# Moving the sums of squares of a query/key normalisation from VectorE to GpSimd in a decoder layer on eight cores

**Profiler page.** How to read it: one execution, slowest core, us unless ns; L and a number is a source line. 1 busy time by engine, 2 the same in 40 slices (tenths; PEclk the granted TensorE clock), 3 DMA queues, 4 the chain that set the end, 5 groups by cost and what they waited for, 6 DMA issues and landing times. The chain is left out here.

```text
span 519.3 us, 9599 instructions; the slowest of 8 cores (516.1 to 519.3 us)
## 1 busy us (share of the span) xinstructions
PE 495.8 (95%) x3667; PEld 466.7 (90%) x3667; DVE 311.8 (60%) x608; ACT 250.7 (48%) x472; POOL 131.6 (25%) x260
## 2 busy tenths in 40 slices
PE   7979999989999899999998999999999999999996
PEld 7878998989999899989998798898899899899985
DVE  2587758586446773477857655465655555555553
ACT  3577744545336352356554443355454554544450
POOL 1311499580833715335404300000000000000000
PEclk9999999999999999999999999999999999999999
DMA  6565602120002110022230041176656655665622
GB/s 164 201 178 164 213 1 82 45 80 22 21 0 82 43 42 1 1 81 83 82 103 22 2 162 42 44 264 184 198 163 201 187 180 179 195 194 167 203 80 82
DMA packets 17469, 57.59 MB, mean 111 GB/s; under 512 B 2832, under 2 KB 2832, under 8 KB 17424
## 3 DMA queue, kind: packets, MB, share of 16 engines
q1 hardware_dynamic: 17424, 56.97, 34.7%
HBM read 55.92 MB, written 1.05 MB: 110 GB/s over the span
## 5 line engine op out<-in xcount | busy, mean ns | idle before, releaser
L1059 PE MATMUL proj_ps<-w_hi,xT_hi 128*128 128x256 f32 x456 | 133.2, 292 | 3.5 <-DVE v_a L891 1.9
L1061 PE MATMUL proj_ps<-w_hi,xT_lo 128*128 128x256 f32 x456 | 128.8, 283 | 0.0
L1060 PE MATMUL proj_ps<-w_lo,xT_hi 128*128 128x256 f32 x456 | 128.8, 282 | 0.0
L1278 DVE TENSOR_TENSOR w_lo<-w_stage,w_hi 128x1024 fp32r<-128x1024 f32 x60 | 73.5, 1226 | 31.5 <-ACT w_hi L1255 31.5
L1059 PEld LDWEIGHTS proj_ps<-w_hi,xT_hi 128*128 128x128 f32 x456 | 87.0, 191 | 4.9 <-issue 2.5
L1060 PEld LDWEIGHTS proj_ps<-w_lo,xT_hi 128*128 128x128 f32 x456 | 87.1, 191 | 0.2
L1061 PEld LDWEIGHTS proj_ps<-w_hi,xT_lo 128*128 128x128 f32 x456 | 87.0, 191 | 0.0
L1255 ACT ACTIVATE w_hi<-w_stage 128x1024 fp32r<-128x1024 f32 x60 | 63.2, 1054 | 30.3 <-PE s_ps L1327 28.6
L1176 PE MATMUL up_ps<-xT_hi,w_hi 128*128 128x256 f32 (+1 forms) x272 | 76.6, 282 | 0.5 <-PEq L347 0.3
L1178 PE MATMUL up_ps<-xT_hi,w_lo 128*128 128x256 f32 (+1 forms) x272 | 76.5, 281 | 0.0
L1177 PE MATMUL up_ps<-xT_lo,w_hi 128*128 128x256 f32 (+1 forms) x272 | 76.5, 281 | 0.0
(11 more groups left out here) (130 smaller groups left out, 931.2 us busy)
## 6 DMA issues: line engine op xcount, KB each, us to landing
w_stage<-w_up_in SPq DMA_DIRECT2D x32, 512.0 KB, 4.0
w_stage<-w_down_in SPq DMA_DIRECT2D x32, 512.0 KB, 4.6
w_stage<-w_in_in SPq DMA_DIRECT2D x16, 512.0 KB, 4.4
probs<-x_in SPq DMA_DIRECT2D x10, 512.0 KB, 5.2
w_stage<-w_out_in SPq DMA_DIRECT2D x8, 512.0 KB, 3.4
w_stage<-w_in_in SPq DMA_DIRECT2D x4, 256.0 KB, 7.2
own_rows<-x_in SPq DMA_DIRECT2D x2, 512.0 KB, 5.7
layer_out<-y SPq DMA_DIRECT2D x4, 256.0 KB, 2.2
```

What stands on the lines that cost most here:

```text
L1059: nc.tensor.matmul(out, xT_hi[:, t, k, :], hi[:, :, k, :], start=(k == 0), stop=False)
L1060: nc.tensor.matmul(out, xT_hi[:, t, k, :], lo[:, :, k, :], start=False, stop=False)
L1061: ins = nc.tensor.matmul(out, xT_lo[:, t, k, :], hi[:, :, k, :], start=False, stop=(k == KT - 1))
L1278: nc.vector.tensor_tensor(w_lo[:, slot, :], stage[:, k % STAGES_2, :], w_hi[:, slot, :].bitcast(F32), ALU.subtract).then_inc(w_lo_done, 1)
```

**Starting point.**

- time, median of 3 (lowest to highest): 520.57 us (520.08 to 521.93)
- profiled execution: time, span of its slowest core: 521.1 us, 519.3 us
- TensorE matmul busy: 495.8 us (95%)
- VectorE busy: 311.8 us (60%)
- ScalarE busy: 250.7 us (48%)
- GpSimd busy: 131.6 us (25%)
- granted TensorE clock of the slowest core: 0.999

**Computes.**

```python
def rms_norm(t, gain):
    t32 = t.astype(jnp.float32)
    y = t32 * lax.rsqrt(jnp.mean(t32 * t32, axis=-1, keepdims=True) + EPS)
    return (y * gain.astype(jnp.float32)).astype(t.dtype)

hn = rms_norm(h, attn_norm_gain[layer])
proj = hn @ w_in[layer]
qa, ka, va, qb, kb, vb = jnp.split(proj, SPLITS, axis=-1)   # then reshaped to heads
qa = apply_partial_rope(rms_norm(qa, q_norm_a[layer]), cos, sin)    # ka, qb, kb likewise
oa, _ = banded_attention(...)         # window 128, sinks
ob = dilated_attention(qb, kb, vb)    # three dilations
h = h + mix @ w_out[layer]
hn = rms_norm(h, mlp_norm_gain[layer])
h = h + jnp.square(jax.nn.relu(hn @ w_up[layer])) @ w_down[layer]
```

**Change tried.** For each of the 18 groups the squares, their sum and the step to `g_var` are done by GpSimd, in the `norm` step of the same list: one product over all elements, six additions that halve the width (64 to 1), each waiting for the one before, and one small multiply-add. VectorE does nothing in that step any more. GpSimd's `norm_root` step no longer waits for `rope_done` and `qk_ready` of its own; `sum_norm` waits for the rotary tables once.

```diff
+            def sum_norm(n):
+                kind, _, t0, nt = GROUPS[n]
+                heads = nt * (4 if kind == "q" else 2)
+                first = raw_slot(kind, t0)
+                qk = raw[:, first:first + heads, :]
+                pool.wait_ge(raw_out, group_chunk(n) + 1)
+                if n == 0:
+                    pool.wait_ge(rope_done, 1)
+                link(nc.gpsimd.tensor_tensor(sq[:, 0:heads, :], qk, qk, ALU.mult))
+                half = HD // 2
+                while half >= 1:
+                    link(nc.gpsimd.tensor_tensor(sq[:, 0:heads, 0:half], sq[:, 0:heads, 0:half], sq[:, 0:heads, half:2 * half], ALU.add))
+                    half //= 2
+                nc.gpsimd.tensor_scalar(g_var[:, n % NORMS, 0:heads], sq[:, 0:heads, 0:1].rearrange("p h o -> p (h o)"), 1.0 / HD, EPS, ALU.mult, ALU.add) \
+                    .then_inc(g_var_done, 1)
 ...
                 if n == 0:
                     pool.wait_ge(consts_ready, 1)
-                    pool.wait_ge(rope_done, 1)
-                wait(pool, qk_ready, n)
 ...
-            does = {"weigh": scale_piece, "norm_root": norm}
+            does = {"weigh": scale_piece, "norm": sum_norm, "norm_root": norm}
 ...
-            def norm(n):
...
-                dve.wait_ge(raw_out, group_chunk(n) + 1)
-                wait(dve, g_link, n)
-                wait(dve, qk_ready, n - NORMS + 1)
-                if n == 0:
-                    dve.wait_ge(rope_done, 1)
-                nc.vector.tensor_tensor(sq[:, 0:heads, :], qk, qk, ALU.mult).then_inc(g_sq_done, 1)
-                dve.wait_ge(g_sq_done, n + 1)
-                nc.vector.tensor_reduce(ss, sq[:, 0:heads, :], AX.X, ALU.add).then_inc(g_link, 1)
-                dve.wait_ge(g_link, n + 1)
-                nc.vector.tensor_scalar(var, ss, 1.0 / HD, EPS, ALU.mult, ALU.add).then_inc(g_var_done, 1)
```

More of the change, by code:

```diff
@@ L999, in residual @@
                         .then_inc(hg_ready, 1)
-            does = {"angles": angles, "scale": scale_begun, "begin": begin_piece, "piece": split_piece, "x_inv": x_inverse, "read": read_chunk, "constants": constants, "masks": masks, "norm": norm,
+            does = {"angles": angles, "scale": scale_begun, "begin": begin_piece, "piece": split_piece, "x_inv": x_inverse, "read": read_chunk, "constants": constants, "masks": masks,
                     "turn_qk": turn_qk, "score": least, "turn_p": turn_p, "values": values, "h": residual}
```

**Effect.** Change in run time: +4.0%.

The kernel takes 542.19 us (median) for 520.64 us of the kernel before, run beside it: a ratio of 1.0401, 95% interval 1.0382 to 1.0420, so 21.5 us slower. One of its four executions, at 549.64 us, had two cores at a clock of 0.93 for 0.97 to 0.98 on the others, and the ratio leaves it out.

A forecast was written before the change was run, and what follows sets the result against it. The prediction took TensorE, at 95% of the span, to bound the kernel, with GpSimd packed in the first unit. Its terms summed as 19 - 3 + 3 - 2 = +17 us, to 537.5 us, range 527 to 544.

The forecast's parts named there:

- ScalarE's fourth variance: First unit: ScalarE asked for it at 71.7 us, GpSimd would give it at about 90.5 us, 19 us late.
- the lead of the two projection buffers: TensorE can run ahead of ScalarE by two projection buffers, which gives back about 3 us.
- what comes later: Three weight pieces before the next key group, later units' query groups and the tail's last key group add 3 us.
- VectorE's relief: Later units: VectorE's lighter load and ScalarE's vanished waits for VectorE's variance, mostly hidden, give back 2 us.
- The first stall: First unit: ScalarE waits for the fourth variance, 19 us late, less 3 us for TensorE's lead.
- The second stall: At the next key group: three further weight pieces ahead of it, within a shared 3 us.
- The tail and the later groups: Query groups of later units and the last key group in the tail, within the same shared 3 us.
- The rival of the prediction: TensorE's projection stalls come from VectorE's crowded order, buffers absorb ScalarE's late readings: 517 us; chance of faster 0.03.

**Why the prediction was right, and where it was too small.**

The forecast was slower by 17 us, to 537.5 us (527 to 544); the kernel took 542.19 us, slower by 21.5 us (ratio 1.0401, 1.0382 to 1.0420). It was added up from four terms: ScalarE's fourth variance 19 us late; 3 us off for the lead of the two projection buffers; 3 us for what comes later (more weight pieces, later query groups, the tail); 2 us off for VectorE's relief. Below, ScalarE's 57 reads of the projection's chunks serve as marks: their order is the same in every kernel, so the n-th read is the same point of the work.

**The main cause.** In the first of the four units GpSimd was already working without a pause from 58 to 98 us (it began the norm of the second group at 63.12 us, of the queries at 67.72, and two weight pieces at 74.99). The change puts one sum of 3.5 us just ahead of that stretch and four of 3.0 to 4.0 us into it. From the 9th to the 18th read the changed kernel lost 22.0 us (median of the eight cores). With the sums of these five groups given back to VectorE, and the other 13 left on GpSimd, it lost nothing there (-0.1 us) and took 520.97 us, ratio 1.0003 (0.9993 to 1.0012).

**Work or wait.** The prediction argued that ScalarE, which walks one list in order, would meet each group's variance behind GpSimd's norm of the group before. That is what the trace shows: 5.31, 7.67, 12.68 and 7.38 us of ScalarE idle for g_var of GpSimd. But this wait is only one way in which GpSimd's lateness reaches TensorE. When GpSimd made the same sums for nobody, so that ScalarE waited for none, the kernel still took 537.92 us; the lateness then reached TensorE as waits of 6.93, 5.41 and 2.81 us for the normalised rows. When the sums stayed in use but stood ahead of the norms, it took 532.06 us. So GpSimd's added work in a packed stretch is what costs; the order decides by which wait, and how much of it, between 11 and 21.5 us.

**The first stall: right, in part by luck.** A sum was put at 4 us (8 heads) and 3 us (4 heads); measured 3.96 and 3.03. The fourth variance was forecast 19 us late. In the two timelines it was 19.7 us late, of which 2.1 us are the different start of the two cores compared; by the reads of one and the same core it was 17.6 us late. Less the lead of the two projection buffers, 16 us were forecast to remain, and from the 9th to the 16th read the median core lost 15.6 us. The lead was put well, for TensorE's three waits came to 14.4 us, 3 us less than ScalarE's lateness. But two misses cancel: the variance was 1.4 us less late than forecast and 1.7 us of waits that the kernel before had there fell away, while the lower clock, worth an estimated 3 us here (210 matmuls of 0.135 us for 0.121 on core 4), was not in the sum.

**The second stall: too small.** Three weight pieces ahead of the next key group, the queries of later units and the tail together were put at 3 us. At the fifth group alone, between the 16th and the 18th read, the median core lost 6.5 us (5.4 to 7.9), of which 1.5 us came back by the 25th. One more sum of 4 us stands there, and the step that was missed is a loop. A weight piece is loaded into a buffer that ScalarE and VectorE must have read first, to round an earlier piece, and both were late by now: on core 4 ScalarE began a piece at 94.46 us, VectorE at 96.62, and the next load into that buffer began at 97.9 and took about 3.5 us. So GpSimd waited 1.25 and 1.64 us for two pieces to land and finished the last at 107.27 us; the sum behind it reached ScalarE at 111.2 us, 7.38 us after it was free. In that place ScalarE also owes TensorE an exponential, and TensorE stood 4.98 us. The price of the loop shows between the cores: on core 2, where VectorE took 2.82 us for its part of one piece (1.23 on core 4), GpSimd's two waits came to 5.1 us, and this core lost 24.6 us from the 9th to the 18th read; on the other seven they came to 2.1 to 2.9 us, and the loss was 21.9 to 22.4. In this stretch the kernel before and those with the sums unread or moved ahead show no such wait.

**The tail and the later groups: a small cost.** They were in the same 3 us. Behind the last read the changed kernel lost 1.2 us (0.4 to 1.3 on the eight cores), as TensorE's wait for the last group of keys grew from 0.4 to 1.5 us; with the additions left out it lost nothing there (0.0 us). With the first five sums back on VectorE, the kernel lost 0.5 to 2.1 us between the 18th and the 25th read, at the first groups left on GpSimd; on core 2 TensorE's wait for GpSimd's rows grew there from 1.5 to 2.5 us.

**VectorE's relief: 3 us, where 2 were credited.** From the 25th to the 57th read, where GpSimd has room, the changed kernel made up 2.9 to 3.0 us on each of the eight cores. So did the kernel with 13 sums moved, while the one in which VectorE still made its sums beside GpSimd's made up nothing (0.0 us). TensorE's named waits in that stretch fell from 4.3 to 2.0 us on core 2. That moving 13 sums left the time at 520.97 us is therefore a balance, of 3.0 us gained against the costs just told, and not the absence of effects. The rival of the prediction, 517 us through this relief, named a gain that exists; the loss in the first unit is seven times as large.

**The sum.** By these stages the median core lost 15.6 + 6.5 - 1.5 - 3.0 + 1.2 = 18.8 us, against 17 forecast. Most of the rest, up to 21.5 us, comes in because the time is that of the slowest core: it lay 3.1 us above the median core in the profiled execution, for 0.7 us before. Two cores stand out, core 2 by the longer wait in the loop, and core 4, which was 3.2 us later than before at the 9th read already, after a mean clock of 0.92 in its first 42 us; why that one, no run shows.

**A sum costs about twice as much here as on VectorE.** For 8 heads GpSimd takes 3.96 us, and VectorE's three operations together take 1.9 us on the mean. The Trainium skill (GPSIMD Engine Reference, Elementwise — side-by-side cycle accounting) has GpSimd about half as fast as VectorE on an elementwise operation with two inputs, and its Engine selection gives a reduction along the free dimension to VectorE. In this trace the elementwise part is closer than that, the product of 128x512 taking 1.04 us for a mean of 0.73 us; the reduction bears the choice out, with 2.56 us for the six additions against 0.69 us for one reduction on VectorE.

**What to carry to other kernels.**

An engine that is 25% busy on average can have no room at all in one stage; look at the stage where the work lands (here GpSimd was busy for 33.6 of the 40 us from 60 to 100 us, five of 18 moves made the loss, and the other 13 came out even). Work that is put into a packed in-order engine is paid even if nobody waits for that work, since everything behind it on that engine is late; an experiment with the work done and its result unused shows this directly. And a change that leaves the time as it was may still be a gain and a cost of the same size: compare stage by stage, at marks that all kernels share, before calling a part of it free.

**What the runs showed of the hardware that was not expected.**

GpSimd's operations shrink far less than their width: in these traces one on 128x512 elements took 1.04 us, on 128x64 elements 0.32 us, and on 128x8 and on 128x4 both about 0.20 us, so six halving additions (2.56 us) cost two and a half times the product over all elements. With the additions left out a sum fell from 3.96 to 1.32 us.

TensorE's granted clock fell in the stretches behind its waits, as the windows of the kernel after show (core 4, TensorE alone: stretch, length, busy, granted clock, DMA share, GB/s):

```profile
68.00:72.00 4.00, 2.20 (x19) 1.00 0.01 4
72.00:78.00 6.00, 1.22 (x11) 0.76 0.00 0
...
92.00:97.00 5.00, 4.28 (x25) 0.64 0.00 0
97.00:104.00 7.00, 6.82 (x58) 1.00 0.35 118
```

It was still at 2.4 GHz in the first stretch, with TensorE busy for about half of it; it fell towards 1.2 GHz in the next, where TensorE was busy 1.22 of 6 us; and when the matmuls ran again from 92.7 us they ran partly at 1.2 GHz (mean 0.64) before it was at 2.4 GHz again from 97 us on.
